# The context's rows are transposed ahead of the fourth tile of the latent projection instead of behind it

**Profile.** One profiled execution on the slowest core, in us unless ns is written; L12 is line 12 of the kernel. 1 busy time (PEld: TensorE's weight loads), 2 busy tenths in 40 slices (PEclk: granted clock), 3 DMA queues, 4 the chain that ended last, 5 costly groups with the idle time before them and its releaser, 6 DMA issues.

```text
span 2127.6 us, 31835 instructions
## 1 busy us (share of the span) xinstructions
PE 1971.5 (93%) x8954; PEld 1476.9 (69%) x8954; DVE 1600.4 (75%) x2191; ACT 1302.8 (61%) x1947; POOL 466.6 (22%) x599
## 2 busy tenths in 40 slices
PE   5899998788999999999986999888999999999995
PEld 3544443477888888888872787366888888888872
DVE  1166674468999999999985333474999999999986
ACT  2214442317888988988961321124889889889871
POOL 2000001202333333333320000021333333333320
PEclk9999999889999999999998899978999999999998
DMA  9244562238999999999979240035999999999967
GB/s 339 85 178 159 205 231 90 114 107 293 381 377 390 383 374 369 376 375 361 386 283 338 66 105 8 25 138 192 366 367 374 388 392 396 375 384 384 375 215 279
DMA packets 185953, 586.52 MB, mean 276 GB/s; under 512 B 41165, under 2 KB 75005, under 8 KB 160688
## 3 DMA queue, kind: packets, MB, share of 16 engines
q1 hardware_dynamic: 145664, 529.52, 66.8%
q0 software_dynamic: 40240, 56.36, 7.3%
HBM read 597.18 MB, written 74.53 MB: 316 GB/s over the span
## 4 chain that ended last, share of the span: by engine, by line
PE 86%; DVE 7%; DMA 3%; ACT 2%; issue 1%; SPq 0%; DVEq 0%; POOLq 0%; ACTq 0%
PE pp L653 20%; PE pp L655 20%; PE pp L654 20%; PE pp L966 5%; PE pp L851 5%; PE pp L728 3%; PE pp L665 2%; PE pp L781 2%; PE pp L993 2%; DMA yl<-rows_of_experts 2%; PE pp L910 1%; DMA adax<-in_ada_w 1%; PE pp L712 1%; PE pp L820 1%; PE pp L809 1%
## 5 line engine op out<-in xcount | busy, mean ns | idle before, releaser
L1486 DVE TENSOR_TENSOR wl<-adaw,wh 128x1024 fp32r<-128x1024 f32 x520 | 613.5, 1220 | 47.4 <-ACT wh L1163 46.8
L1163 ACT ACTIVATE wh<-adaw 128x1024 fp32r<-128x1024 f32 x532 | 541.0, 1086 | 19.9 <-PE pp L655 19.5
L653 PE MATMUL pp<-wh,xTh 128*128 128x512 f32 x1040 | 420.3, 404 | 11.9 <-DVE xTl L1608 11.9
L654 PE MATMUL pp<-wl,xTh 128*128 128x512 f32 x1040 | 409.4, 394 | 0.0
L655 PE MATMUL pp<-wh,xTl 128*128 128x512 f32 x1040 | 408.6, 393 | 0.0
L1486 DVE TENSOR_TENSOR wl<-raw,wh 128x1024 fp32r<-128x1024 f32 x260 | 307.0, 1222 | 39.0 <-ACT wh L1163 38.9
L622 POOL DMA_INDIRECT rows_of_experts<-yo,yid x130 | 133.7, 1028 | 718.5 <-ACT yo L1215 707.3
L1163 ACT ACTIVATE wh<-raw 128x1024 fp32r<-128x1024 f32 x260 | 263.7, 1082 | 0.0
L653 PE MATMUL pp<-wh,hTh 128*128 128x512 f32 x552 | 229.2, 415 | 13.5 <-DVE hTl L1499 10.0
L653 PEld LDWEIGHTS pp<-wh,xTh 128*128 128x128 f32 x1040 | 198.7, 191 | 50.2 <-DVE xTl L1608 6.2
L655 PEld LDWEIGHTS pp<-wh,xTl 128*128 128x128 f32 x1040 | 197.2, 190 | 42.3
(11 more groups left out here) (299 smaller groups left out, 2652.1 us busy)
## 6 DMA issues: line engine op xcount, KB each, us to landing
adaw<-in_exp_w_gate SPq DMA_DIRECT2D x195, 512.0 KB, 5.4
adaw<-in_exp_w_up SPq DMA_DIRECT2D x195, 512.0 KB, 6.9
adaw<-in_exp_w_down SPq DMA_DIRECT2D x65, 1024.0 KB, 7.4
raw<-in_exp_w_down SPq DMA_DIRECT2D x65, 1024.0 KB, 7.4
adaw<-in_ada_w SPq DMA_DIRECT2D x22, 2048.0 KB, 7.5
raw<-in_exp_w_gate SPq DMA_DIRECT2D x65, 512.0 KB, 4.8
raw<-in_exp_w_up SPq DMA_DIRECT2D x65, 512.0 KB, 6.8
yl<-rows_of_experts SPq DMA_DIRECT2D x16, 1536.0 KB, 9.5
```

Source lines behind the costliest of these rows:

```text
L653: mmul(o, lh, rh, start=start, stop=False)
L654: mmul(o, lh, rl, start=False, stop=False)
L1163: nc.scalar.activation(wh[:, u, cols], raw(r)[:, cols], ACT.Copy).then_inc(s["whd" if u == 2 else "whg"], 1)
L1486: ins = V.tensor_tensor(wl[:, u, cols], raw(r)[:, cols], wh[:, u, cols].bitcast(f32), ALU.subtract)
```

**Starting point.**

| what | value |
|---|---|
| median of three runs | 2130.59 us (2128.73 to 2133.28) |
| the profiled execution's own time | 2129.45 us |
| its span in the trace | 2127.6 us |
| TensorE (PE) busy | 1971.5 us, 93% |
| VectorE (DVE) busy | 1600.4 us, 75% |
| ScalarE (ACT) busy | 1302.8 us, 61% |
| GpSimd (POOL) busy | 466.6 us, 22% |
| DMA | 586.52 MB, mean 276 GB/s |
| chain that ended last, by engine | PE 86%, DVE 7%, DMA 3%, ACT 2% |

**Task.**

```python
a  = modulate(rmsnorm(h,  norm_mix_w[i]), sh1,  sc1)     # 512 latent tokens
ac = modulate(rmsnorm(hc, norm_mix_w[i]), csh1, csc1)    # 256 context tokens
# even_mixer:
u_a, cq, ckv, kr = split_even(a @ w_in)                  # cq 256, ckv 128, kr 32 columns
uc_kv = ac @ w_in[:, IN_A + Q_LORA:]
ckv_c, kr_c = uc_kv[..., :KV_LORA], uc_kv[..., KV_LORA:]
k_c, v_c = mla_kv(ckv_c, kr_c, kv_norm_w, w_ukv, None)
k_l, v_l = mla_kv(ckv, kr, kv_norm_w, w_ukv, rope)
q_l = mla_q(cq, q_norm_w, w_uq, rope)
```

**Change tried.** The program's order is changed on two engines. TensorE turns the context's rows ahead of the fourth latent tile (`t == TT - 1`) instead of ahead of the first context tile; its wait for all the context's modulations stays ahead of the first context tile. ScalarE copies out three latent tiles, then the turned context, then does the eight modulations, and copies out the fourth latent tile behind them, ahead of the two context tiles. No operation, size or buffer is changed.

```diff
             pe.wait_ge(wlat_in, 16)
             for t in range(TT + TC):
+                if t == TT - 1:
+                    rows_turned(1)
                 if t == TT:
-                    rows_turned(1)
                     pe.wait_ge(t_out, 3 * KC)
                 if t >= 2:
                     pe.wait_ge(lat_out, t - 1)
```

```diff
             stats(1)
-            latents(0, TT)
+            latents(0, TT - 1)
             turned(1)
             act.wait_ge(ada_col, 3)
             act.wait_ge(t_out, 2 * KC)
@@
                                      scale=acol[:, 1, 1, k:k + 1], bias=acol[:, 0, 1, k:k + 1]).then_inc(t_out, 1)
 
-            latents(TT, TT + TC)
+            latents(TT - 1, TT + TC)
             act.wait_ge(lat_out, TT + TC)
```

**Outcome.** New time over old: 0.9966, so close to no change.

The changed kernel took 2123.38 us (median of 7 runs, 2120.61 to 2124.50) against 2129.83 us for the kernel before, timed beside it: 6.45 us less, ratio 0.9966 with an interval of 0.9954 to 0.9977. It is faster by 0.34%, a little more than the 6.1 us forecast.

What follows compares the result with a forecast made beforehand. The prediction took TensorE to set the end where the change acts, except for one hole. Its terms, 4.6 + 1.8 = 6.4 us less a few tenths, gave 2130.6 - 6.1 = 2124.5 us, between 2120.5 and 2128.0.

Steps and rivals of the forecast that it cites:

- TensorE's wait of 4.6 us for the modulations goes entirely: Between the context's transposes and the first context tile: the fourth latent tile, 5.6 us, fills the hole, saving 4.6 us.
- The modulations are done about 1 us before the fourth tile ends and the first context tile wants them: On ScalarE, under the fourth latent tile: modulations end at 64.95 us, the tile at about 66.0.
- The late copy of the fourth latent tile holds nothing up: ScalarE copies that tile at about 66 us; only the second context tile, starting near 68, needs its bank.
- 1.8 us because the first context tile no longer runs at a lowered clock: First context tile on TensorE: without the hole it takes 1.8 us instead of 3.6, saving 1.8 more.
- The transposes might pull the clock down onto a full tile: Transposes ahead of the fourth latent tile lower its clock and shift later low stretches: about 2136 us; slower, chance 0.04.
- The gain travels to the end: From this stretch to the kernel's end: DMA moved almost nothing from 62 to 76 us, so no transfer replaces the wait.
- A few tenths taken off, 6.1 instead of 6.4: Whole kernel: the sum of 6.4 us cut to 6.1 for small gaps and a later stage giving something back.

**Why the prediction was right.**

The main cause of the measured 6.45 us (2129.83 to 2123.38): TensorE no longer stands still for 4.60 us while ScalarE scales and shifts the context's eight chunks, and no longer starts the next tile at half clock because it stood. The stretch between the copy of the third latent tile and the rotary keys shrank by 6.40 us, from 18.64 to 12.24.

- **TensorE's wait of 4.6 us for the modulations goes entirely.** Right. In the trace of the changed kernel the modulations end at 66.55 us, 0.65 us before the copy of the fourth latent tile begins, and TensorE waits for none of them. It is ScalarE's order that makes this: with TensorE's new order kept, but ScalarE copying the fourth tile out ahead of the modulations, they began only behind that tile, TensorE waited 4.50 us again, and the kernel was not measurably faster than before (ratio 0.9997, 0.9988 to 1.0007).
- **The modulations are done about 1 us before the fourth tile ends and the first context tile wants them.** Mis-sized, without harm: they ended 0.65 us before the fourth tile's copy began, and 0.45 us before the first context tile's first matmul at 67.00. The prediction took 22.42 / 4 = 5.6 us for a latent tile, but the first of the four runs partly at the lower clock; the copies of the third and fourth tile in the kernel before are 62.48 - 57.32 = 5.16 us apart. The work that covers the modulations was so 0.4 us shorter than assumed.
- **The late copy of the fourth latent tile holds nothing up.** Right: only the second context tile needs its bank. The copy was through at 67.20 + 0.49 = 67.69, and the second context tile started about 1.8 us behind the first, at 68.8.
- **1.8 us because the first context tile no longer runs at a lowered clock.** Right in the sum, but it is two things. With TensorE kept busy by useless matmuls during the wait, the kernel before held a granted clock of 1.00, its first context tile took 2.09 us instead of 3.62, and it took 2128.02 us (ratio 0.9990, 0.9981 to 0.9999). So 1.53 us are the clock. The remaining 0.31 us is the restart behind a wait: the tile takes 2.09 us from its start to its copy when a wait stands ahead of it, and 1.78 from copy to copy when none does. In the changed kernel it starts 0.20 us before the copy of the tile ahead of it, an overlap that is gone behind a wait; what makes up the other 0.11 us, no run tried. 4.60 + 1.53 + 0.31 = 6.44, and the stretch shows 6.40. The Trainium skill ("TensorE: Matmul & The Clock Gate", Part 1: The HAM clock gate) says that the clock is gated by how busy TensorE has been recently, and that a throttled array runs at 1.2 GHz instead of 2.4. The trace agrees: the kernel before has a granted clock of 0.50 in the wait from 67 us on, and with the wait filled it is 1.00.
- **The transposes might pull the clock down onto a full tile.** This was the way to a slower kernel of about 2136 us, a figure worked out from no row, and it did not happen: between 62 and 71 us, right behind the transposes, the changed kernel has a granted clock of 1.00.
- **The gain travels to the end.** Right. With one modulation instead of eight in the old order that stretch shrank by 4.94 us and the kernel by 4.67 (2.6 to 6.8). In the two traces of the change, the changed kernel is ahead by 5.23 us at the rotary keys (75.96 against 70.73), by 4.57 at the first out-projection (347.59 against 343.02), by 6.56 at the second (1319.47 against 1312.91) and by 6.1 in the span. The 5.23 is less than 6.40 since in this one run the first three latent tiles took 18.64 us instead of 17.28, at a mean granted clock of 0.53 between 40 and 46 us instead of 0.74. That is scatter of the start: with ScalarE's copy moved they took 17.18, with one modulation 18.15. The later ups and downs of 2 us are of the size in which the seven runs of the changed kernel themselves differ (2120.61 to 2124.50).
- **A few tenths taken off, 6.1 instead of 6.4.** Not needed: the medians differ by 6.45 us, though the interval of the ratio, 4.9 to 9.8 us of 2129.83, doesn't tell the two apart.

One part of the scatter can be seen: TensorE waits on reads of the experts' rows at the end of each expert stage, and they differ from run to run. In the chain of waits of the kernel before, the longest such read of the first layer takes 12.02 us, and in that of the changed kernel 7.29 us:

```profile
1143.33 12.02 DMA yl<-rows_of_experts
```

```profile
1138.66 7.29 DMA yl<-rows_of_experts
```

The length of this read doesn't go with the time gained: with ScalarE's copy put back ahead of the modulations, which gained nothing, it took 7.17 us, and with one modulation in the old order, which gained 4.67, it took 11.32. With useless matmuls in the wait it took 8.32. With one trace of each, whether the order has a hand in it stays open. The read starts 4.67 us earlier in the changed kernel, near the 4.57 of the first out-projection ahead of it, and the second out-projection, behind it, is 6.56 earlier. Of the 2.0 us by which the lead grew, 1.04 had come by the next work of VectorE behind the expert stage (1165.80 against 1160.19, 5.61 earlier) and the rest comes behind it. What makes these parts differ no run tried.

**What to carry to other kernels.**

A wait on the engine that sets the end can cost more than its length in the profile (here 4.60 us of waiting cost 6.40; a wait of 1.19 left the clock at 1.00): look at the granted clock and at the first tile behind it, and compare that tile with its twin. To fill such a wait, take work that is independent of what is waited for, and move it on both engines: in an in-order engine the consumer of the moved work must stand behind the operations it is to cover, or the wait comes back, here 4.50 us of 4.60. Count the cover from tiles at full clock, not from the mean of a group whose first tile ran slower.

**What the runs showed of the hardware.**

The granted clock fell at different moments of two equally long waits, and the tile behind them shows nothing of it. In the kernel before TensorE had stopped at 65.98, behind thinly spaced transposes, and the clock was down at about 67, about 3.6 us before the work came back at 70.59:

```profile
66.00:67.00 1.00, 0.00 (x0) 0.00 (x0) 0.00 (x0) 0.91 (x3) 0.95 (x1) 1.00 0.07 16
67.00:68.00 1.00, 0.00 (x0) 0.00 (x0) 0.00 (x0) 1.00 (x4) 0.95 (x1) 0.51 0.00 0
...
73.00:74.00 1.00, 1.00 (x7) 1.00 (x7) 0.00 (x0) 0.00 (x0) 0.00 (x0) 0.58 0.00 0
```

In the changed kernel with ScalarE's copy of the fourth tile put back ahead of the modulations, it had stopped behind a full tile at 65.75, and the clock stayed at 1.00 until the last of the wait and fell at its end, about when the work came back at 70.25:

```profile
69.00:70.00 1.00, 0.00 (x0) 0.00 (x0) 0.00 (x0) 1.00 (x3) 0.00 (x0) 1.00 0.00 0
70.00:71.00 1.00, 0.75 (x3) 0.75 (x4) 0.00 (x0) 0.20 (x1) 0.00 (x0) 0.54 0.00 0
...
73.00:74.00 1.00, 1.00 (x8) 1.00 (x8) 0.00 (x0) 0.13 (x1) 0.00 (x0) 0.75 0.00 0
```

A full clock in the wait itself is therefore no sign that the wait is cheap: in both kernels the tile behind it took 3.62 us instead of 2.09. With one run of each in the trace, it stays open whether the work ahead of the wait or chance made the difference. A second surprise is how much the start of the latent projection varies between runs whose program is the same up to there: 17.18 to 18.64 us for the first three tiles, with a granted clock between 40 and 46 us of 0.77 in the one and 0.53 in the other; the 1.46 us between them are over a fifth of what the change is worth.
